# A hybrid decoder layer: gate products in quarters behind each inversion step, decay masks moved to VectorE, and the first expert rows picked as rows and then turned

## The diff under test

A "G" is now a quarter of a gate product (two chunks of K). New places Y1 to Y5 in `PART_AT` lie behind the products Y and YT of each step, and the parts are dealt out anew. The decay masks are no longer added by a matmul with the identity: VectorE adds them while it moves the spread rows from PSUM to SBUF, and ScalarE takes the exponential in place there. The output products of a chunk are issued as four with the state and then four with the new values, where the two kinds alternated. The picks of the first expert rows give rows (128 slots x 512 columns, three matmuls a half), which ScalarE copies to SBUF and TensorE turns, as for later groups; the second pair is picked after the first expert's product and not after the second's.

```diff
-    PART_AT = [{"raw": "GG", "forms": "B", "KK": "GG", "X0": "B", "X1": "G", "X2": "G", "X3": "B", "X4": "G", "X5": "G",
-                "wT": "B", "vn0": "GG", "vn1": "BGGB", "hb": "GGGG"},
-               {"raw": "B", "forms": "G", "KK": "G", "X0": "B", "X1": "G", "X2": "G", "X3": "B", "X4": "B", "X5": "G",
-                "wT": "G", "vn0": "BGG", "vn1": "BGGB", "hb": "GGGG"},
-               {"raw": "B", "forms": "G", "KK": "G", "X0": "B", "X1": "GG", "wT": "B", "vn": "GG", "hb": "GGGG"}]
-
+    PART_AT = [{"raw": "GGGG", "forms": "B", "KK": "GGGG", "X0": "B", "X1": "G", "Y1": "G", "X2": "G", "Y2": "G", "X3": "B",
+                "Y3": "G", "X4": "G", "Y4": "G", "X5": "G", "Y5": "B", "wT": "GG", "vn0": "GGB", "vn1": "GGGGB",
+                "hb": "GGGGGGGG"},
+               {"raw": "B", "forms": "GG", "KK": "GG", "X0": "B", "X1": "G", "Y1": "G", "X2": "G", "Y2": "G", "X3": "B",
+                "Y3": "G", "X4": "G", "Y4": "G", "X5": "G", "Y5": "B", "wT": "GG", "vn0": "BGG", "vn1": "BGGGGB",
+                "hb": "GGGGGGGG"},
+               {"raw": "B", "forms": "GG", "KK": "GG", "X0": "B", "X1": "GG", "Y1": "GG", "wT": "B", "vn": "GGGG",
+                "hb": "GGGGGGGG"}]
...
-        def masked_rows(name, b, row, t):
+        def spread_rows(name, b, row, t):
 
             t0, n = TILES[t]
-            neg = cst[0:n, C_NEGS:C_NEGS + n] if t == 2 else cst[0:n, C_NEGP:C_NEGP + n]
             o = use(name, b)
-            pe.matmul(o[0:n, 0:H * n].rearrange("p (h l) -> p h l", h=H), ident[0:n, 0:n],
-                      bc(neg.unsqueeze(1), n, H, n), start=True, stop=False)
             for h in range(H):
                 ins = pe.matmul(o[0:n, h * n:(h + 1) * n], cst[0:H, C_SEL + 128 * h:C_SEL + 128 * h + n],
-                                row[:, t0:t0 + n], start=False, stop=(h == H - 1))
+                                row[:, t0:t0 + n], start=True, stop=True)
             ins.then_inc(full[b], 1)
...
-        def gate_half(j, c, half):
-
-            if half == 0:
+        def gate_quarter(j, c, quarter):
+
+            if quarter == 0:
                 merges[0] += 1
                 if c % 4 == 0:
                     pe.wait_ge(*unit_ready(("gate", j, c // 4)))
                 use(("mg", j, c), 5 + merges[0] % 2)
             b = uses[("mg", j, c)][0]
             w = unit(("gate", j, c // 4))
-            for k in range(4 * half, 4 * half + 4):
+            for k in range(2 * quarter, 2 * quarter + 2):
                 ins = pe.matmul(PS[:, b, 0:T], w[:, 512 * k + 128 * (c % 4):512 * k + 128 * (c % 4) + 128], hT[:, k, :],
                                 start=(k == 0), stop=(k == KD - 1))
-            if half:
+            if quarter == 3:
                 ins.then_inc(full[b], 1)
                 unit_last[("gate", j, c // 4)] = ("mg", j, c)
...
+                part_at(t, f"Y{k}")
...
                         pe.matmul(o[r, hv], qdT[:, hc], Sp[:, hv], start=(h == 0), stop=False,
                                   skip_group_check=True)
+                    for h in range(H):
+                        hc = slice(h * n + L * c, h * n + L * c + L)
+                        hv = slice(128 * h, 128 * h + 128)
                         ins = pe.matmul(o[r, hv], QKT[r, hc], vn[r, hv], start=False, stop=(h == H - 1),
...
+        for pr_ in range(2):
+            for hf in range(2):
+                use(("pick", pr_, hf), (6, 7, 3, 4)[2 * pr_ + hf])
...
-                pe.wait_ge(*gtaken("xT", 2 * pr_ + hf, 0, 0))
-                o = gbank("xT", 2 * pr_ + hf)
-                for c in range(4):
-                    for t, (t0, n) in enumerate(TILES):
-                        ins = pe.matmul(o[:, 128 * c:128 * c + 128],
-                                        h2p[0:n, t, 512 * hf + 128 * c:512 * hf + 128 * c + 128],
-                                        pick[pr_][0:n, t, :], start=(t == 0), stop=(t == 2))
-                ins.then_inc(gfull("xT", 2 * pr_ + hf), 1)
+                for t, (t0, n) in enumerate(TILES):
+                    ins = pe.matmul(bank_of(("pick", pr_, hf)), pick[pr_][0:n, t, :],
+                                    h2p[0:n, t, 512 * hf:512 * hf + 512], start=(t == 0), stop=(t == 2))
+                ins.then_inc(full[uses[("pick", pr_, hf)][0]], 1)
 
         def turn_slots(pr_, p, g):
 
-            if g == 0 and isinstance(p, int) and pr_ < FIRST_PAIRS:
-                pick_rows(pr_)
-                return
-            pe.wait_ge(*((sg(f"xg{pr_}"), 16 * (3 * p + g)) if g else
-                         (sg(f"xf{pr_}"), 16 * (p + (pr_ >= FIRST_PAIRS)))))
+            picked = g == 0 and isinstance(p, int)
+            if not picked:
+                pe.wait_ge(*((sg(f"xg{pr_}"), 16 * (3 * p + g)) if g else (sg(f"xf{pr_}"), 16 * p)))
             for hf in range(2):
+                if picked:
+                    pe.wait_ge(*taken(("pick", pr_, hf)))
...
+            if g == 0 and isinstance(p, int):
+                pick_rows(0)
             if g == 0:
                 turn_slots(0, p, 0)
             for e in range(EG):
                 gate_up(e, p, g)
+                if e == 0 and g == 0 and isinstance(p, int):
+                    pick_rows(1)
...
-            act.wait_ge(*filled(("dl", t)))
+            act.wait_ge(*taken(("dl", t)))
             act.wait_ge(*taken("cols"))
-            if t == 1:
-                act.wait_ge(sg("dT_free"), 1)
             for h in range(H):
-                ins = run(dx[0:n, h * n:(h + 1) * n], bank_of(("dl", t))[0:n, h * n:(h + 1) * n], ACT.Exp,
+                ins = run(dx[0:n, h * n:(h + 1) * n], dx[0:n, h * n:(h + 1) * n], ACT.Exp,
                           bias=cols[0:n, t, COL_RS, h:h + 1])
-            ins.then_inc(freed(("dl", t)), 1)
+            ins.then_inc(sg("decays"), 1)
...
-            act.wait_ge(*filled(("dG", t)))
+            act.wait_ge(*taken(("dG", t)))
             for h in range(H):
-                ins = run(dG[0:n, h * n:(h + 1) * n], bank_of(("dG", t))[0:n, h * n:(h + 1) * n], ACT.Exp,
+                ins = run(dG[0:n, h * n:(h + 1) * n], dG[0:n, h * n:(h + 1) * n], ACT.Exp,
                           bias=cols[0:n, t, COL_G, h:h + 1])
-            ins.then_inc(freed(("dG", t)), 1)
+            ins.then_inc(sg("decays"), 1)
...
+        def picked_out(pr_):
+
+            for hf in range(2):
+                copy_out(("pick", pr_, hf), xg[pr_][:, 512 * hf:512 * hf + 512], bank_of(("pick", pr_, hf)))
+
+        picked_out(0)
...
-                for e in range(3):
+                half_sigmoid(0)
+                if g == 0 and isinstance(p, int):
+                    picked_out(1)
+                for e in (1, 2):
...
+        def with_mask(name, t, o):
+
+            n = TILES[t][1]
+            neg = cst[0:n, C_NEGS:C_NEGS + n] if t == 2 else cst[0:n, C_NEGP:C_NEGP + n]
+            dve.wait_ge(*filled((name, t)))
+            tt(o[0:n, 0:H * n].rearrange("p (h l) -> p h l", h=H),
+               bank_of((name, t))[0:n, 0:H * n].rearrange("p (h l) -> p h l", h=H), bc(neg.unsqueeze(1), n, H, n),
+               ALU.add).then_inc(freed((name, t)), 1)
...
+            with_mask("dl", t, dx)
...
-            dve.wait_ge(*taken(("dl", t)))
+            dve.wait_ge(sg("decays"), t + 1)
...
+            with_mask("dG", t, dG)
...
-            dve.wait_ge(*taken(("dG", t)))
+            dve.wait_ge(sg("decays"), 4 + t)
```

More of the change, by code:

```diff
@@ L593, in rest_of @@
         g, b = done["G"], done["B"]
-        while g < 2 * len(GATES) or b < len(BRANCHES):
-            for part in "GGB":
-                if part == "G" and g < 2 * len(GATES):
+        while g < 4 * len(GATES) or b < len(BRANCHES):
+            for part in "GGGGB":
+                if part == "G" and g < 4 * len(GATES):
                     order.append(part)
                     g += 1
-                if part == "B" and b < min(len(BRANCHES), g // 2):
+                if part == "B" and b < min(len(BRANCHES), g // 4):
                     order.append(part)
@@ L762, in first_forms @@
             turn(("kT", t), 1, k_t[0:n, t, :], n)
-            masked_rows(("dl", t), 3, ROW_RL, t)
+            spread_rows(("dl", t), 3, ROW_RL, t)
         def query(h):
@@ L1022, in part @@
             parts_done[which] += 1
-            if which == "G" and n < 2 * len(GATES):
-                gate_half(*GATES[n // 2], n % 2)
+            if which == "G" and n < 4 * len(GATES):
+                gate_quarter(*GATES[n // 4], n % 4)
             if which == "B" and n < len(BRANCHES):
-                assert parts_done["G"] >= 2 * n + 2
+                assert parts_done["G"] >= 4 * n + 4
                 branch(*BRANCHES[n])
@@ L1047, in turn_raw @@
                 ins.then_inc(full[b], 1)
-            masked_rows(("dG", t), 1, rowG, t)
+            spread_rows(("dG", t), 1, rowG, t)
         def states_out(h):
@@ L1202, in _ @@
         for c in (6, 7):
-            for half in range(2):
-                gate_half(1, c, half)
+            for quarter in range(4):
```

(8 more changed lines are left out.)

## The program it belongs to

```python
h = rmsnorm(x, norm_mix)                        # 288 x 1024
h_a, ... = mlstm_chunked(q, k, v, i, log_f, C0, n0, m0)   # branch one, chunks of 64
# branch two, the delta rule, per chunk and head:
diff = gam[..., :, None] - gam[..., None, :]
decay_mat = jnp.where(incl, jnp.exp(jnp.where(incl, diff, 0.0)), 0.0)
a_mat = jnp.where(strict, bc[..., :, None] * kk * decay_mat, 0.0)
sol = lax.linalg.triangular_solve(a_mat + jnp.eye(L), rhs, ...)
v_new = u_c - w_c @ Sm
o = q_dec @ Sm + qk @ v_new
# branch three: attention over 256 memory rows
mixed = (sigmoid(gate_a) * (h_a @ w_br_mlstm) + sigmoid(gate_b) * (h_b @ w_br_gdn)
         + sigmoid(gate_c) * (h_c @ w_br_xattn))
x = x + mixed @ w_out
x = x + hier_moe(rmsnorm(x, norm_ffn), ...)     # best group, best two of its four experts
```

## Baseline

| | |
|---|---|
| time, median of 3 (lowest, highest) | 805.88 us (805.53, 806.75) |
| the profiled execution's own time, its span | 805.48 us, 803.6 us |
| TensorE matmuls busy | 737.7 us, 92% |
| VectorE busy | 277.5 us, 35% |
| ScalarE busy | 162.3 us, 20% |
| granted TensorE clock, mean | 0.98 |
| inversion and states of the first prompt tile, 265 to 352 us | TensorE 83.36 of 87 us, DMA share 0.18 |
| the second, 352 to 430 us | TensorE 73.34 of 78 us, DMA share 0.30 |
| routing and first picks, 535 to 574 us | TensorE 37.71 of 39 us |
| experts, 640 to 760 us | TensorE 94.27 of 120 us, DMA share 1.01 to 1.02 |

### Profiler output for the unedited kernel

How to read it: one execution, slowest core, us unless ns; L and a number is a source line. 1 busy time by engine, 2 the same in 40 slices (tenths; PEclk the granted TensorE clock), 3 DMA queues, 4 the chain that set the end, 5 groups by cost and what they waited for, 6 DMA issues and landing times.

```text
span 803.6 us, 10696 instructions
## 1 busy us (share of the span) xinstructions
PE 737.7 (92%) x4447; PEld 435.5 (54%) x4447; DVE 277.5 (35%) x720; ACT 162.3 (20%) x373; POOL 62.1 (8%) x93
## 2 busy tenths in 40 slices
PE   6999999999988999998999999999999878878894
PEld 3444558777755776776777765555534323323221
DVE  1250121465773661464145235242113100110244
ACT  2221221221265411321131310320010000000014
POOL 3010200010230000000010011003000000001010
PEclk9999999999999999999999999999999998999898
DMA  8983700941595602023323554975999999999981
GB/s 260 315 286 104 211 1 1 342 173 48 191 385 185 218 2 105 1 63 149 105 66 116 176 214 124 425 288 188 410 406 429 409 425 429 413 423 401 427 343 62
DMA packets 49326, 187.24 MB, mean 233 GB/s; under 512 B 5224, under 2 KB 5469, under 8 KB 45178
## 3 DMA queue, kind: packets, MB, share of 16 engines
q1 hardware_dynamic: 39994, 155.55, 50.3%
q0 software_dynamic: 9280, 30.96, 11.6%
HBM read 174.43 MB, written 16.83 MB: 238 GB/s over the span
## 4 chain that ended last, share of the span: by engine, by line
PE 77%; DMA 12%; DVE 4%; issue 2%; ACT 2%; SPq 1%; DVEq 0%; ACTq 0%
PE PS L656 13%; PE PS L1002 12%; DMA arena<-in_w_exp_down 8%; PE PS L1388 8%; PE PS L1014 6%; PE PS L746 6%; PE PS L1418 6%; DMA ring<-in_w_exp_down 3%; PE PS L667 2%; PE PS L1295 2%; PE PS L772 2%; PE PS L642 2%; PE PS L734 1%; PE PS L1374 1%; PE PS L1055 1%
## 5 line engine op out<-in xcount | busy, mean ns | idle before, releaser
L1388 PE MATMUL PS<-ring,arena 128*64 128x512 f32 x416 | 93.5, 603 | 9.2 <-issue 9.2
L1002 PE MATMUL PS<-hT,ring 128*128 128x288 f32 x384 | 98.8, 411 | 0.0
L1726 ACT ACTIVATE arena<-PS 128x512 f32<-128x512 f32 (+8 forms) x126 | 50.1, 420 | 199.3 <-PE PS L1002 69.2
L1002 PEld LDWEIGHTS PS<-hT,ring 128*128 128x128 f32 x384 | 71.2, 190 | 19.6 <-issue 0.8
L656 PE MATMUL PS<-ring,hT 128*128 128x512 f32 x160 | 70.2, 595 | 0.0
L1388 PEld LDWEIGHTS PS<-ring,arena 128*64 128x64 f32 x416 | 32.9, 139 | 64.9 <-issue 64.9
L1726 ACT ACTIVATE brT<-PS 128x256 f32<-128x256 f32 (+4 forms) x37 | 15.6, 425 | 212.0 <-PE PS L1388 166.1
L1014 PE MATMUL PS<-brT,ring 128*128 128x288 f32 x192 | 52.6, 421 | 1.7 <-DVE arena L2495 1.7
L746 PE MATMUL PS<-hT,ring 128*128 128x288 f32 x192 | 50.7, 420 | 0.0
L656 PEld LDWEIGHTS PS<-ring,hT 128*128 128x128 f32 x160 | 29.9, 190 | 36.9 <-issue 36.9
L2896 DVE SCALAR_TENSOR_TENSOR brT<-brT,PS 128x256 f32<-128x256 f32 x16 | 6.7, 420 | 108.5 <-ACT brT L1726 108.5
(11 more groups left out here) (388 smaller groups left out, 906.4 us busy)
## 6 DMA issues: line engine op xcount, KB each, us to landing
ring<-in_w_in SPq DMA_DIRECT2D x15, 2048.0 KB, 13.2
ring<-in_w_exp_gate SPq DMA_DIRECT2D x13, 2048.0 KB, 24.0
ring<-in_w_exp_up SPq DMA_DIRECT2D x13, 2048.0 KB, 24.6
ring<-in_w_exp_down SPq DMA_DIRECT2D x8, 2048.0 KB, 24.9
arena<-in_w_exp_down SPq DMA_DIRECT2D x6, 2048.0 KB, 28.2
arena<-in_w_exp_gate SPq DMA_DIRECT2D x3, 2048.0 KB, 14.5
arena<-in_w_exp_up SPq DMA_DIRECT2D x3, 2048.0 KB, 19.9
moe_in<-in_table SPq DMA_DIRECT2D x2, 2048.0 KB, 20.0
```

The costliest lines, as they stand in the source:

```text
L1002: ins = pe.matmul(PS[:, b, 0:T], w[:, 512 * k + 128 * (c % 4):512 * k + 128 * (c % 4) + 128], hT[:, k, :], start=(k == 0), stop=(k == KD - 1))
L1388: ins = pe.matmul(o[64 * hf:64 * hf + 64, :], hg[:, k, 64 * e:64 * e + 64], w[:, :, 512 * k + 256 * hf:512 * k + 256 * hf + 256], start=(k ...
L1726: return act.activation(o, i, f, **kw)
```

## Timing with the edit

The kernel now needs 1.3% less time.

The changed kernel takes 795.66 us (median, 794.77 to 799.02) where the kernel before takes 806.32 in the same runs: a ratio of 0.9873, 95% interval 0.9839 to 0.9907, 1.3% faster. The profiled execution took 794.97 us with a span of 793.2 us, 10.4 us less than before.

A forecast was written before the change was run, and what follows sets the result against it. TensorE was taken to bound most of the changed stretch, the weight stream setting the pace after about 600 us; 5.0 - 1 + 4.0 + 3.8 - 1.5 + 1 = 11.3 us, from 805.9 to 794.6 us, range 790 to 800.5.

The forecast's parts named there:

- the gaps: Inversion steps in two tiles: TensorE's idle 0.37 us between steps and 1.02 us after the last, covered by moved work; 5.0 us.
- the output products: Output products of a chunk: grouped by kind, a block takes about 1.9 us, not 2.88; 4.0 us over four blocks.
- the masks: Two stages, two full tiles and a small one each: mask products leave TensorE, 3.8 us saved, minus 1.5 us waiting.
- the picks: Picking expert rows: first pair falls from 8.24 us to 5.2 plus some 1.3; second delays a release; 1 us counted.
- more changes of shape: Inversion steps: more changes of matmul shape on TensorE may give back about 1 us of the 5.0 us.
- ScalarE's wait for VectorE's addition: Decay masks: ScalarE waits for VectorE's addition, which in the first branch may hold up the bank copies; minus 1.5 us.
- the side effect that the forecast had named: Experts: the second pick, now before the second expert, delays that release; in the slower case the weight stream is dry 3 us.

## Looking back

### Why the prediction was right, and which of its terms were not

The forecast was 794.6 us, from a sum of 11.3 us, with a range of 790 to 800.5; the kernel took 795.66 us, 10.7 less than the kernel before. The direction, the place and the largest causes were right. All four terms missed in size: the gaps came out 1.7 us above the count, the output products 0.6, the masks 1.0 and the picks 1.0 below it. That these misses nearly cancel, to 0.9 us, is luck.

The main cause of the gain is the work put behind each inversion step, 5.7 us. With the parts back in their old places and all else as changed, the stretch from the first inversion step to the output projection grew from 203.7 to 209.4 us, and with the new places alone in the kernel before it fell from 215.5 to 208.2 us, of which 1.7 us is a half clock that stayed away. The second cause is the order of the output products, 3.4 us, the third the masks, 1.3 us.

| term | forecast | measured, by putting it back | |
|---|---|---|---|
| gaps behind the steps closed, less more changes of shape | 5.0 - 1 = 4.0 | 5.7 | a wait for the merge was left out |
| output products grouped | 4.0 | 3.4 | the changed block takes 2.03, not 1.9 us |
| masks off TensorE, less waits | 3.8 - 1.5 = 2.3 | 1.3 | 0.2 in the first branch, 1.1 in the second |
| picks | 1 | 0 | eaten by the weight stream |
| sum | 11.3 | 10.4 | the spans differ by 10.4, the medians by 10.7 |

The gaps: eight idle times of 0.37 us and two of about 1 us between the inversion's products were to be closed by work that is only moved. They were closed, and with them went a wait of 1.37 us in the second tile, in which a branch product waited for VectorE to merge the one before; it stood in the kernel before and was not counted. One more of these idle times, 0.3 us in the third tile, went too. The 1 us set aside for more switches between shapes fits: the idle times that come back with the old places add up to 3.0 + 2.3 + 1.4 = 6.7 us and the kernel's stretch grows by 5.7. That the missing 1 us is the switches was not tested by itself.

The output products: the four with the state and the four with the new values run over 128 and 64 rows. Alternating, TensorE's weight loads stop for 0.17 us at each change, and a block of 16 instructions takes 2.88 us; grouped it takes 2.03 us, where 1.9 was forecast. With the alternation alone put back the kernel took 798.8 us against 795.7. The Trainium skill, "TensorEngine Tiling (Array Packing)", section Key Properties, says that a change of tiling mode drains TensorE; the trace agrees: the weight loads stop at each change, and a change costs 0.14 us.

The masks are the step whose mechanism failed. The sum took the full length of the mask products, 0.86 us for a full tile, in both branches, and set 1.5 us against it for ScalarE's wait for VectorE's addition. That harm, exponentials that slip and banks that stay full, did not come: TensorE's waits for ScalarE are the same. What came in its place was larger: TensorE had been waiting for VectorE just behind these products. Without them its waits in the first branch grew from 2.0 to 3.9 us, and the branch got only 0.2 us shorter. The first mask of the delta rule lies ahead of a wait as well, before the memory caches are read, which grew from 0.8 to 1.6 us. Only those of its second and third tile were on the path, 0.86 + 0.22 = 1.1 us, and that is what putting the masks back cost between the first inversion step and the output projection. With them put back alone the kernel took 797.7 us against 795.7, 0.7 us more than these 1.3 us.

The picks: the sum let 1 us of them reach the end. TensorE's part was right in kind, 1.05 us saved by the first expert's product and 2.15 us by the third's. None of it arrives: with the old picks put back the kernel took 795.9 us. From 580 us on the DMA share is 1.00, and the reload that sets the rest is issued in 7.57 us where it took 4.29: the weight stream paces that part. And the stream itself came later, by the side effect that the forecast had named: with the second pair picked ahead of the second expert's product, that expert's slots come back 74.2 us behind the first output projection, not 69.1. In the 20 us behind that the DMA share is 0.95, where it is 1.01 with the old picks put back (and 0.91 to 0.95 in all four kernels with the new picks, 1.00 or 1.01 in the three with the old ones). That is about 1.2 us of a full stream, an estimate from 0.06 of 20 us; it fits the issue, which ends 0.9 us later behind the output projection than with the old picks. A kernel with the new picks in the old order was not run.

The clock was in no term. The profiled executions of both kernels have one fall to half clock that the other has not, 1.68 us before and 1.65 us after; that they cancel is luck too. With the masks and with the old places put back the medians lie 0.7 and 2.6 us above what the stretches account for. Their profiled executions have three and four falls in the first 560 us where the changed kernel has two, but so have those with the old order and the old picks, three each, whose medians keep to their stretches within 0.3 us. So the number of falls alone does not explain the excess.

### What to carry to other kernels

Look at the order of the idle times inside a dependent chain, not at their share: TensorE was 94 to 96% busy there, and a dozen idle times of 0.3 to 1.4 us were worth 5.7 us once the filler work was cut small enough to stand behind every wait instead of every other one. A product taken off TensorE saves its length only where no wait follows it; where one does, the wait takes it up, as 1.9 us here left 0.2, and the list of waits before the change says so. Products over different numbers of rows are better issued in groups than in turns, and what is saved beside a stream that is already full ends in its queue.

### What the runs showed that was not expected

TensorE's clock falls to half here and there in a kernel that keeps it over 90% busy, and in the first 560 us most falls cost about 1.7 us. The places wander between kernels whose code there is the same: at 117 us in three of the runs and not in the others, at 263 us in the four kernels that have the masks on VectorE, and not in the three that have them on TensorE, at 371 us in the kernel before alone.

At 263 us something differs just ahead: TensorE is idle for 1.6 us in the four kernels where the clock falls and for 0.8 us in the three where it stays full, because the first mask product of the delta rule is gone. So the masks' move may itself have brought the 1.65 us of half clock there, more than the 1.3 us that it saved; no run varied that wait alone, and with the masks back on TensorE the median was still 2.0 us higher. At 371 us the same comparison says the opposite: behind the same wait of 1.37 us the clock fell in the kernel before and stayed full with the old places put back into the changed kernel, so a wait alone does not set it off. What does is open.

That limits what a median tells. With the old places put back five of the six executions took 803.97 to 804.15 us, and all six had a mean granted clock of 0.967 to 0.972, where those of the changed kernel had 0.975 to 0.982: all six took longer than the 801.4 us that the stretch of 5.7 us accounts for, so the excess is not scatter. There only the comparison of stretches gave the size of a part.
